# Thirteen V groups beside the top-k, finer dots in the recurrence, and six projections moved into tile 1's attention

### Which function is being tuned?

```python
h = rms_norm(x, norm1_gain)                     # (tokens, 1024)
p = h @ w_in                                    # 3080 columns: q, k|v, gate, hq, hf, hi, hg
att = fox_attend(q, F, qpos, k, v, F, kpos)     # 8 heads of 64, forget gates, causal
o, S = hgrn_chunk(S, hq, hk, hlogf, hi)         # 4 heads, state 128x128
x = x + concat(att, hgrn_output(o, hg)) @ w_out
h2 = rms_norm(x, norm2_gain)
# peer_ffn: product-key retrieval
q = (h2 @ w_query).reshape(T, 8, 2, 128)
s = einsum('thcd,hcnd->thcn', q, sub_keys)      # top 16 of 128 twice, then 16 of 256
gate = softmax(top_s)                           # eidx: 8 x 16 = 128 experts of each token
act = gelu(einsum('thkd,td->thk', expert_u[eidx], h2))
y = einsum('thk,thkd->td', gate * act, expert_v[eidx])
```

### Which lines change?

Four things. (1) NEXT_PLACES puts 13 instead of 10 groups of V beside the top-k; beside tile 1's top-k all 16 groups of tile 0 stand, so that none is left for tile 2's attention. (2) The dots get new places inside the recurrence ("subtract", "multiply", "gram0", "gram3"), with fewer at "start", "masks", "out" and "rows". (3) Of the 25 items six, tiles 2 to 4 of the q and the hi projections, move out of tile 0 (three sample heads, three meta heads) into heads 0 to 5 of tile 1; two half tiles (late) take their results, and SyncE stores them. (4) As xt_all and w_in are still needed then, the first 64 gathers (tile 0's U rows) use five slots only; after them the ring has 17.

The diff, cut to its core:

```diff
-DOT_PLACES = [("start", 8)] + [(f"head{h}", 7) for h in range(HEADS)] + [
-    ("levels", 5), ("masks", 5), ("gram1", 4), ("gram2", 4), ("out", 14), ("rows", 32)]
+DOT_PLACES = [("start", 7)] + [(f"head{h}", 7) for h in range(HEADS)] + [
+    ("subtract", 3), ("levels", 5), ("multiply", 3), ("masks", 4)] + [(f"gram{h}", 3) for h in range(HG)] + [
+    ("out", 12), ("rows", 26)]
 LEFT_PLACES = [("start", 2)] + [(f"head{h}", 2) for h in range(HEADS)] + [
-    ("levels", 1), ("masks", 1), ("gram1", 1), ("gram2", 1)]
-NEXT_PLACES = [("top", 10)]
+    ("levels", 1)]
+NEXT_PLACES = [("top", 13)]
+FIRST_NEXT = 16
 LATER = TILES - 1
-ITEM_PLACES = [(f"sum{b}", 1) for b in range(3, 6)] + [("start", 1)] + [
-    (f"head{h}", 1) for h in range(HEADS)] + [(f"meta{h}", 1) for h in range(HEADS)] + [
-    ("levels", 2), ("masks", 1), ("gram1", 1), ("gram2", 1), ("norm", 0), ("out", 0)]
+ITEM_PLACES = [(0, place, n) for place, n in [(f"sum{b}", 1) for b in range(3, 6)] + [("start", 1)] + [
+    (f"head{h}", 1) for h in range(5)] + [(f"meta{h}", 1) for h in range(5)] + [
+    ("levels", 2), ("masks", 1), ("gram1", 1), ("gram2", 1)]] + [(1, f"head{h}", 1) for h in range(6)]
 LATER_STORES = 10
 ITEMS = 1 + len(GROUP_COLS) * LATER
+N_LATE = 2 * (LATER - 1)
+FIRST_RING = 5
...
         w_query_sb = arena[:, DC * D:2 * DC * D].rearrange("p (c n) -> p c n", c=DC)
-        ring = [arena[:, n * D:(n + 1) * D] for n in [*range(2 * DC, DC + RING), *range(DC)]]
+        ring = [arena[:, n * D:(n + 1) * D] for n in [DC + RING - 1, *range(LATER), *range(2 * DC, 3 * DC), *range(LATER, DC)]]
+        late = [xt_all[:, 0, half * 512:(half + 1) * 512] for half in range(2)]
...
             "w_fg_in", "x_later_in", "later_ready", "later_turned", "later_evac"))
-        hq_stored = sem("hq_stored")
+        hq_stored, late_stored = sem("hq_stored"), [sem("late_stored0"), sem("late_stored1")]
...
         item_plan, sigmoid_plan, n_items, last_items = {}, {}, 0, []
-        for place, n in ITEM_PLACES:
-            item_plan[place] = list(range(n_items, n_items + n))
-            sigmoid_plan[place] = last_items
-            n_items, last_items = n_items + n, item_plan[place]
+        for tile, place, n in ITEM_PLACES:
+            item_plan[tile, place] = list(range(n_items, n_items + n))
+            sigmoid_plan[tile, place] = last_items
+            n_items, last_items = n_items + n, item_plan[tile, place]
         assert n_items == ITEMS
         def group_of(item):
-            return (item - 1) // LATER, (item - 1) % LATER
+            n_first = ITEMS - N_LATE
+            if item < n_first - 2:
+                return (item - 1) // LATER, (item - 1) % LATER
+            if item < n_first:
+                return item - n_first + len(GROUP_COLS), 0
+            return len(GROUP_COLS) - 2 + (item - n_first) // (LATER - 1), 1 + (item - n_first) % (LATER - 1)
...
             n_next = sum(quads for _, quads in NEXT_PLACES) * QUAD
-            if t > 1:
+            if t == 1:
+                n_next = FIRST_NEXT * QUAD
+            if t > 2:
...
             for place, quads in NEXT_PLACES:
-                values_at[t, place] = range(taken, min(end, taken + quads * QUAD))
+                values_at[t, place] = range(taken, min(end, taken + (FIRST_NEXT if t == 1 else quads) * QUAD))
...
+
+        slot_of, before, fill_of, last_in = [], [], [], {}
+        for i in range(len(order)):
+            slot = i % FIRST_RING if i < SLOTS // 2 else (i - SLOTS // 2 + FIRST_RING) % RING
+            slot_of.append(slot)
+            before.append(last_in.get(slot))
+            fill_of.append(1 + (0 if before[i] is None else fill_of[before[i]]))
+            last_in[slot] = i
+        assert all(k is not None for _, k, _ in order[0:SLOTS // 2])
...
                         sp.wait_ge(hq_stored, 16)
+                    if t == 2:
+                        for stored_half in late_stored:
+                            sp.wait_ge(stored_half, 16 * N_LATE // 2)
                     sp.dma_start(act[:, :], staged[t - 1]).then_inc(act_in, 16)
+                if t == 1:
+                    for n in range(ITEMS - N_LATE, ITEMS):
+                        g, i = group_of(n)
+                        at = {G_Q: SQ, G_HI: SHI}[LATER_ORDER[g]]
+                        sp.wait_ge(item_evac, n + 1)
+                        sp.dma_start(staged[i, :, at:at + 512], late[n % 2]).then_inc(late_stored[n % 2], 16)
...
                 pool.dma_start(staged.rearrange("t p n -> p t n")[:, :, at:at + n], src).then_inc(stored, 16)
+            def store_first(at, src):
+                pool.dma_start(staged[0, :, at:at + 512], src).then_inc(stored, 16)
...
             for g, group in enumerate(LATER_ORDER):
-                pool.wait_ge(item_done, 1 + LATER * (g + 1))
+                n_items = 1 + LATER * (g + 1) if g < len(GROUP_COLS) - 2 else ITEMS - N_LATE + g + 1 - len(GROUP_COLS)
+                pool.wait_ge(item_done, n_items)
                 n = len(GROUP_COLS) + g + 2
...
                     pool.wait_ge(item_sigmoid, LATER * (g + 1))
-                pool.wait_ge(item_evac, 1 + LATER * (g + 1))
+                pool.wait_ge(item_evac, n_items)
...
                         load_w_query(c)
-                    store(SQ, buf_f)
+                    store_first(SQ, buf_f[:, 0, :])
                 else:
-                    store(SHI, buf_a)
+                    store_first(SHI, buf_a[:, 0, :])
...
             def slot_free(i):
-                if i < RING:
+                if i == SLOTS // 2:
+                    pool.wait_ge(item_done, ITEMS)
+                    for stored_half in late_stored:
+                        pool.wait_ge(stored_half, 16 * N_LATE // 2)
+                if before[i] is None:
                     return
-                _, k, n = order[i - RING]
+                _, k, n = order[before[i]]
...
                 if k is not None:
-                    gather_u(k, ring[i % RING], row_in[i % RING])
+                    gather_u(k, ring[slot_of[i]], row_in[slot_of[i]])
                 else:
-                    gather_v(*value_of(n), ring[i % RING], row_in[i % RING])
+                    gather_v(*value_of(n), ring[slot_of[i]], row_in[slot_of[i]])
...
             def item_evacs(t, place):
-                if t:
-                    return
-                for n in item_plan[place]:
+                for n in item_plan.get((t, place), ()):
...
                     e = {G_HQ: buf_b, G_HF: buf_c, G_HGATE: buf_f}.get(group)
-                    if raw is not None:
+                    if n >= ITEMS - N_LATE:
+                        if n >= ITEMS - N_LATE + 2:
+                            eng.wait_ge(late_stored[n % 2], 16 * ((n - ITEMS + N_LATE) // 2))
+                        last = eng.activation(late[n % 2], psum, ACT.Copy)
+                    elif raw is not None:
...
             def project_items(t, place):
-                if t:
-                    return
-                for n in item_plan[place]:
+                for n in item_plan.get((t, place), ()):
...
                         at = v_place[n + i]
-                        pe.wait_ge(row_in[at % RING], 16 * (at // RING + 1))
+                        pe.wait_ge(row_in[slot_of[at]], 16 * fill_of[at])
                     pe.wait_ge(vdiag_done, n + QUAD)
...
                                             diag_v[:, at * STRIP:(at + 1) * STRIP],
-                                            ring[v_place[n + i] % RING][:, half * 512:(half + 1) * 512],
+                                            ring[slot_of[v_place[n + i]]][:, half * 512:(half + 1) * 512],
...
             def item_sigmoids(t, place):
-                if t:
-                    return
-                for n in sigmoid_plan[place]:
+                for n in sigmoid_plan.get((t, place), ()):
...
                     at = u_place[k]
-                    eng.wait_ge(row_in[at % RING], 16 * (at // RING + 1))
-                    dot(ring[at % RING], dots_all[:, k:k + 1], u_free)
+                    eng.wait_ge(row_in[slot_of[at]], 16 * fill_of[at])
+                    dot(ring[slot_of[at]], dots_all[:, k:k + 1], u_free)
...
                     eng.tensor_tensor(out[:, :, 1, :], src[:, :, 1, :], mid, ALU.subtract)
+                    if l == NL // 2:
+                        some_dots(t, "subtract")
...
                                           halves(what, HW // (2 * m), m)[:, :, side, :], ALU.mult)
+                    if l == NL // 2:
+                        some_dots(t, "multiply")
...
                     eng.wait_ge(at_ready, HG * t + h + 1)
-                    if h in (1, 2):
-                        some_dots(t, f"gram{h}")
+                    some_dots(t, f"gram{h}")
...
                 item_sigmoids(t, "out")
-                if t == 0:
-                    eng.wait_ge(item_done, ITEMS)
```

### Where does the old version spend its time?

One profiled execution on the slowest core, in us unless ns is written; L12 is line 12 of the kernel. 1 busy time (PEld: TensorE's weight loads), 2 busy tenths in 40 slices (PEclk: granted clock), 3 DMA queues, 4 the chain that ended last, 5 costly groups with the idle time before them and its releaser, 6 DMA issues.

```text
span 2222.4 us, 15688 instructions
## 1 busy us (share of the span) xinstructions
PE 1229.6 (55%) x4932; PEld 540.3 (24%) x4932; DVE 1260.9 (57%) x2795; ACT 371.9 (17%) x1034; POOL 1151.0 (52%) x1197
## 2 busy tenths in 40 slices
PE   5899976435871456735554673555467222323554
PEld 2544443224320133301122230122322000000110
DVE  3345132586597697974438697444779655555001
ACT  1222111021130111211111121111113100001211
POOL 3012100072347754657775465777546477777773
PEclk8799997755995667965656797567678556565687
DMA  9212326295869989989998997999899799999997
GB/s 335 88 58 70 140 95 209 81 402 201 341 251 359 409 321 400 411 317 409 409 409 305 412 411 308 409 409 409 326 411 410 300 410 409 409 410 409 411 409 302
DMA packets 203825, 722.03 MB, mean 325 GB/s; under 512 B 23152, under 2 KB 25440, under 8 KB 202592
## 3 DMA queue, kind: packets, MB, share of 16 engines
q0 software_dynamic: 171552, 625.58, 71.7%
q1 hardware_dynamic: 32192, 95.45, 11.7%
HBM read 704.71 MB, written 15.70 MB: 324 GB/s over the span
## 4 chain that ended last, share of the span: by engine, by line
DVE 25%; PE 24%; DMA 23%; POOL 11%; issue 5%; ACT 3%; DVEq 0%; POOLq 0%; ACTq 0%
DMA arena<-peer_expert_v,idx_v 13%; POOL arena L559 6%; DMA arena<-peer_expert_u,idx_all 6%; DVE arena L1340 5%; POOL arena L553 5%; PE PD L915 4%; PE PB L1205 4%; PE PD L995 3%; PE PB L1184 3%; PE PA L1184 2%; DMA lev<-w_out 2%; DVE lev L1536 2%; DVE lev L1545 2%; DMA lev<-peer_w_query 2%; DVE w L1473 2%
## 5 line engine op out<-in xcount | busy, mean ns | idle before, releaser
L553 POOL DMA_INDIRECT arena<-peer_expert_u,idx_all x576 | 543.6, 944 | 522.6 <-DVE arena L1340 186.2
L1340 DVE SCALAR_TENSOR_TENSOR arena<-arena,PC 128x1024 f32<-128x1024 f32 x576 | 676.0, 1218 | 162.9 <-DMA arena<-peer_expert_u,idx_all 156.0
L995 PE MATMUL PD<-arena,diag_v 128*32 128x512 f32 x1792 | 376.9, 908 | 574.8 <-DMA arena<-peer_expert_v,idx_v 503.6
L559 POOL DMA_INDIRECT arena<-peer_expert_v,idx_v x576 | 550.2, 955 | 241.4 <-issue 150.0
L995 PEld LDWEIGHTS PD<-arena,diag_v 128*32 128x32 f32 x1792 | 80.5, 143 | 828.7 <-issue 828.4
L769 ACT ACTIVATE diag_v<-consts,gate_all 128x32 f32<-128x32 f32 x576 | 135.8, 309 | 510.1 <-PE PD L995 386.9
L915 PE MATMUL PD<-arena 128*128 128x512 f32 x384 | 174.3, 609 | 0.0
L1405 DVE TENSOR_TENSOR PA<-PA,consts 128x128 f32<-128x128 f32 (+4 forms) x56 | 14.0, 250 | 258.1 <-PE PA L1053 257.8
L995 PE MATMUL PA<-arena,diag_v 128*32 128x512 f32 x512 | 89.4, 833 | 75.5 <-DMA arena<-peer_expert_v,idx_v 75.5
L1184 PE MATMUL PB<-lev,rows_t 128*128 128x512 f32 x160 | 88.2, 711 | 18.8 <-DMA lev<-w_out 13.2
L915 PEld LDWEIGHTS PD<-arena 128*128 128x128 f32 x384 | 73.1, 195 | 85.5 <-issue 84.6
(11 more groups left out here) (269 smaller groups left out, 1459.6 us busy)
## 6 DMA issues: line engine op xcount, KB each, us to landing
lev<-w_out SPq DMA_DIRECT2D x40, 512.0 KB, 10.2
lev<-peer_w_query SPq DMA_DIRECT2D x40, 512.0 KB, 8.4
arena<-w_in SPq DMA_DIRECT2D x8, 2048.0 KB, 14.7
arena<-peer_expert_u,idx_all POOLq DMA_INDIRECT x576, 10.3
arena<-peer_expert_v,idx_v POOLq DMA_INDIRECT x576, 12.7
arena<-w_in POOLq DMA_DIRECT2D x4, 2048.0 KB, 8.8
act<-staged SPq DMA_DIRECT2D x4, 1796.0 KB
staged<-arena POOLq DMA_DIRECT2D x7, 1024.0 KB, 4.8
```

What stands on the lines that cost most here:

```text
L553: pool.indirect_dma_start(slot, None, peer_expert_u[0], bass.IndirectOffsetOnAxis(ap=idx_all[:, k:k + 1], axis=0)).then_inc(arrived, 16)
L559: pool.indirect_dma_start(slot, None, peer_expert_v[0], bass.IndirectOffsetOnAxis(ap=idx_v[:, k:k + 1], axis=0)).then_inc(arrived, 16)
L995: ins = pe.matmul(psum[c * STRIP:(c + 1) * STRIP, half * 512:(half + 1) * 512], diag_v[:, at * STRIP:(at + 1) * STRIP], ring[v_place[n + i ...
L1340: eng.scalar_tensor_tensor(out=slot, in0=slot, scalar=1.0, in1=h2_dots[:, :], op0=ALU.mult, op1=ALU.mult, accum_out=out).then_inc(free, 1)
```

### How long did it take before?

| what | value |
|---|---|
| time, median of 3 | 2223.14 us (2222.36 to 2225.99) |
| profiled execution | 2224.64 us, span 2222.4 us |
| busy PE, DVE, ACT, POOL | 1229.6, 1260.9, 371.9, 1151.0 us |
| moved by DMA | 722.03 MB, mean 325 GB/s |
| indices of tile 0 written (L1586) | 438.5 us |
| indices of tile 4 written (L1586) | 1748.2 us |
| PE's granted clock, 425 to 475 us | 0.50 |
| U gather, issue to landing | 10.3 us (median) |
| V gather, issue to landing | 12.7 us (median) |

### Did it help?

Faster: a run takes 1.5% less time than it did.

The changed kernel takes 2191.13 us (median of 3, 2188.74 to 2192.68) against 2223.14 us before: ratio 0.9851, 95% interval 0.9831 to 0.987, 32 us less. The profiled execution has a span of 2186.6 us against 2222.4.

The account below looks back on a forecast made before the run. TensorE sets the pace until tile 0's top-k, the gather queues after tile 1, where only dry stretches can be won. From 2223 us, 45 (holes) and 8 (dots) off, 10 (later top-k) added: 2180 us, range 2152 to 2208.

Parts of the forecast that it names:

- The holes at the end of the top-k: Ends of four top-ks, queues idle 54 us while U waits for new indices; more V groups win 45 us.
- The finer dots: Recurrence: dots at more places fill shallower dips near 800, 1200 and 1600 us; 8 us won over three tiles.
- The six projections moved from tile 0 into tile 1: Heads of tiles 0 and 1: about 30 us saved in tile 0, 35 to 45 us added in tile 1.
- The five slots for tile 0's U rows and late weights: Tile 1: a few us, counted in its top-k coming about 10 us later.
- The sum: Whole kernel: 2223 - 45 - 8 + 10 = 2180 us.
- the half clock of that stage: Tile 1's heads: TensorE starts at granted clock 0.5, a product costs twice as much, a head becomes about 10 us.

### Why was the prediction right in its direction and size, and where it was not?

The main cause of the 32 us is the V groups beside the top-k. They alone took the kernel from 2221.2 to 2193.9 us, because GpSimd no longer runs out of gathers before the new indices (it had waited for them four times, 78.1 us in all). With them the queue time lost in the four top-ks of tiles 1 to 4 fell from 54.2 to 14.8 us; the queue time lost in a stage is its length times (1 - its rate / 410 GB/s), 410 being the rate of full queues. The projections alone gave 7.4 us, the dots alone cost 9.0. The three sum to 25.7 us less; the whole change gave 32, so some 6 us come from their working together or lie within the spread of the runs, which was not settled. In the changed kernel itself only the first hole is closed (24.6 to 0.0 us lost). Its three later top-ks lose 26.6 us where they lost 29.6, and with the dots back at their old places 4.0: the finer dots took back what the V groups had won there.

- **The holes at the end of the top-k, where V groups were to win 45 of 54 idle us.** Right in mechanism, too large. The holes were there and they were filled (39.4 us won in the top-ks by the V groups alone, and 12.0 in the attentions behind them), but 22.4 us went out again elsewhere: the 12 more gathers that stand beside the top-k are missing in the recurrence (the stage after the attention), where lost time rose from 39.1 to 55.2 us, and in the stretch of w_out (6.3 us). The term measured 27 us. The step that failed was to treat the extra gathers as new work for the queues; they are the same gathers, taken from a place that was not full either. That the gain is not relief of the recurrence was tried: with its V groups moved into the attention and nothing more beside the top-k the kernel took 2243.2 us, 20.6 more than before. Nor is it the deepest hole alone: with that one filled it took 2213.5 us.
- **The finer dots (VectorE's work on U rows, spread over more places of the recurrence), 8 us to be won.** Wrong in sign: they cost 9.0 us alone, and with their old places the changed kernel takes 2182.8 us, 8 less than with the new ones (these two in separate sets, their intervals against the kernel before overlap a little). The dips they fill are real (lost time in the recurrences 39.1 to 25.8 us), but VectorE has 10 us more work in a stage that it bounds, which makes it 4 to 5 us longer, and ahead of the top-k the ring fills earlier with V rows whose weights are not ready: GpSimd waits 15.4 us for a slot at tile 3 and not 6.9. With the finer dots alone the top-ks lost 74.7 and not 54.2 us.
- **The six projections moved from tile 0 into tile 1, 30 us saved and 35 to 45 paid, net 10 lost.** Wrong in sign. The saving was right: tile 0's indices came 29.2 us earlier. The price was the mis-sized term: tile 1's attention went from 45.9 to 62.0 us, 16 us and not 35 to 45. The prediction carried the half clock of that stage (0.50 before) over to it, but six products of 7 us each fill TensorE and it was granted 1.00 from about 420 us; each head took 8.1 us and not 10, and its own matmuls became faster. The Trainium skill, page "TensorE: Matmul & The Clock Gate", section "What's actually happening", says that "the default state is throttled, and activity releases the throttle"; by that sentence, the trace agrees (0.50, 0.78, 1.00 in three successive windows of 10 us, the first without a matmul).
- **The five slots for tile 0's U rows and late weights, a few us.** They are seen: the recurrence of tile 1 runs at 154 GB/s and not 230, and in each kernel with the projections moved 6 MB more, about 12 gathers, lie behind the gelu of tile 1. That is 15 us of queue time, which fell mostly into the hole of that top-k (24.6 us before, 10.4 with the projections alone), so it cost little. That the five slots held these V gathers back is argued from the order of the ring; it was not tried by itself.
- **The sum.** 43 us were forecast and 32 came. That the total was this close is in part luck: two errors of 17 us, on the projections and on the dots, had opposite signs; the V groups were 18 us too large, and the parts together gave 6 us more than they did one by one.

### What carries over to other kernels?

Where queues are full nearly everywhere, a gather moved into a hole is worth what it fills there minus what it leaves behind: count the lost queue time of every stage, by the rate, before and after. Work for an engine can be a gift to its neighbours when that engine stands at the half clock: look at what clock the stage will have with the new work in it. And in a ring that is filled in program order, consuming one kind of row sooner can bring the wait for the next kind forward and make it longer. Compare stages at the same point of the work, and not at the same time: the same 25 us of two kernels can lie in different stages.

### What did the runs show of the hardware?

In these top-ks most of GpSimd's indirect gathers take 0.94 us and follow each other at 0.30, 1.24 us in all; the queues need 1.28 us for one (0.52 MB at 409 GB/s). A queue that has run low is therefore hardly filled up again. In the changed kernel, with a wait of 15.0 us for a slot at the start of tile 3's top-k, its V gathers land 5.9 us after their issue (median); with the V groups alone, after a wait of 6.5 us, 13.1 us after it. The rate in stretches of 5 us through this top-k, GB/s:

| kernel | from the gelu to the indices |
|---|---|
| changed kernel | 409, 428, 325, 335, 400, 388, 371, 395, 418, 326, 294, 294 |
| V groups alone | 405, 434, 402, 405, 410, 412, 409, 408, 410, 408, 410, 409 |

The first dip is the wait. The second, at the end, comes where some issues are slow. Both kernels have five slow issues in this top-k, of 2.02 to 2.50 us, and where more gathers were on their way the rate does not show them. In tile 4's top-k of the changed kernel five of 35 issues took 2.02 to 2.49 us. GpSimd, and VectorE at the same time:

```profile
1704.60 0.94 POOL L595 DMA_INDIRECT arena<-peer_expert_v,idx_v  x1 [0.31 <-issue]
1705.84 2.49 POOL L595 DMA_INDIRECT arena<-peer_expert_v,idx_v  x1 [0.30 <-issue]
1708.64 2.02 POOL L595 DMA_INDIRECT arena<-peer_expert_v,idx_v  x1 [0.30 <-PE PD L1041]
1710.96 0.94 POOL L595 DMA_INDIRECT arena<-peer_expert_v,idx_v  x1 [0.30 <-issue]
```

```profile
1705.23 2.29 DVE L1618 TENSOR_TENSOR w<-lev,consts 128x2048 f32<-128x2048 f32 x1
1707.56 2.29 DVE L1620 TENSOR_TENSOR w<-w,lev 128x2048 f32<-128x2048 f32 x1
1709.88 2.29 DVE L1621 TENSOR_REDUCE lev<-w 128x128 f32<-128x2048 f32 x1
```

All five began during such a tensor_tensor over 2048 elements with both inputs in SBUF, each ended 0.81 or 0.82 us after it, and together they cost 6.3 us of issue. An issue that had begun before the tensor_tensor kept its 0.94 us, as the first one shown, and no issue beside a TENSOR_REDUCE alone was slow. The Trainium skill, page "SBUF — State Buffer", section "Who interferes with whom", says that a VectorE instruction with two SBUF inputs contends with a GpSimd instruction that reads SBUF, and that a tensor_reduce on trn2 never does; by that, these rows agree. No run here took the overlap away.
